# Layers written out, half subtractions around the mean, column sums behind the low pass, earlier statistics

### Which function is being tuned?

```python
def rmsnorm(x, g):                      # mean over the 2048 features
    y = x * rsqrt(mean(x * x, axis=-1) + 1e-6)
    return y * g

def first_block(x, ...):                # 256 tokens, d = 2048, two layers
    for layer in range(2):
        hn = rmsnorm(h, norm_mix_pre[layer])
        mix = gmlp_shortconv_mixer(hn, ...) if layer == 0 else dilated_attention_mixer(hn, ...)
        h = h + rmsnorm(mix, norm_mix_post[layer])
        f = square(relu(rmsnorm(h, norm_mlp_pre[layer]) @ w_up[layer])) @ w_down[layer]
        h = h + rmsnorm(f, norm_mlp_post[layer])

def second_block(x, ...):               # two layers of a hybrid of three attentions
    for layer in range(2):
        h = rms_norm(x, pre_w)
        proj = h @ w_in                 # 2048 x 5952
        ...                             # differential, sliding-window and latent attention, gated: y
        x = x + rms_norm(y @ w_out, post_w)

reference = second_block(first_block(x))   # all float32
```

### Which lines change?

The loop over the two layers of the second block is written out on all four compute engines, so that every count in it is a constant; the inner loops stay. In a passage the last conversion of a chunk is cut in two halves on ScalarE and on VectorE: ScalarE's halves lie before and after the last square, VectorE's before and after the mean (behind an MLP the last addition comes ahead of both). In the last product of a branch the column sums of the squares so far stand behind the low pass. The first product group starts its first block of `xs` on the high half alone. The statistics of the next norm are hooked into the fourth product at its units 0 and 6. The last layer's conversions for chunks that no product reads are left out.

```diff
--- before.py
+++ after.py
@@ -73,7 +73,7 @@
 SUBLN_EPS = 1e-5
 MASKED = -1e30
 NORM_GROUPS = [(0, 1), (1, 1)] + [(b, 2) for b in range(2, KB, 2)]
-STAT_AT, SPREAD_AT = 4, 12
+STAT_AT, SPREAD_AT = 0, 6
 LATE = 4
 LATENT = 4
 COLS = 3 * P
@@ -320,21 +320,30 @@
                     for part in range(2):
                         nc.tensor.matmul(whole, w_high[:, s, kt * P:(kt + 1) * P], x[:, kt, part, :],
                                          start=(kt == 0 and part == 0), stop=False)
-                pe.wait_ge(sem("square_added"), squares_post(m) + KB - 1)
-                column_sums(sum_sq[:, :], True, False)
                 pe.wait_ge(low_ready, c + 1)
                 for kt in range(KB):
                     mm = nc.tensor.matmul(whole, w_low[:, s, kt * P:(kt + 1) * P], x[:, kt, 0, :],
                                           start=False, stop=(kt == KB - 1))
                 mm.then_inc(product_done, 1)
+                pe.wait_ge(sem("square_added"), squares_post(m) + KB - 1)
+                column_sums(sum_sq[:, :], True, False)
 
             def product_first(c, n):
 
                 pe.wait_ge(high_ready, c + 3)
                 pe.wait_ge(low_ready, c + 3)
                 pe.wait_ge(summed, c - 1)
-                first_of[0] = 0
-                for kt in range(KB):
+                pe.wait_ge(sem("xs_high"), KB * n + 1)
+                for s in range(3):
+                    nc.tensor.matmul(acc[s][:, 0:TOKENS], w_high[:, s, 0:P], xs[:, 0, 0, :], start=True, stop=False,
+                                     skip_group_check=True)
+                    low_unit(s, 0, xs, False)
+                pe.wait_ge(sem("xs_ready"), KB * n + 1)
+                for s in range(3):
+                    nc.tensor.matmul(acc[s][:, TOKENS:], w_high[:, s, 0:P], xs[:, 0, 1, :], start=False, stop=False,
+                                     skip_group_check=True)
+                first_of[0] = None
+                for kt in range(1, KB):
                     pe.wait_ge(sem("xs_ready"), KB * n + kt + 1)
                     for s in range(3):
                         high_unit(s, kt, xs)
@@ -580,7 +589,7 @@
             mlp_section(C_MLP1, 96, 3, 6, 3)
 
 
-            with pe.Fori(0, LAYERS) as l:
+            for l in range(LAYERS):
                 c0, u0, o0, v0, r0 = C_LAYER2 + N_LAYER2 * l, 16 + 28 * l, 16 + 16 * l, 16 + 9 * l, 8 + 8 * l
                 rot0 = 32 + 22 * l
                 stat_post(3 + l, r0 - 1)
@@ -765,6 +774,13 @@
             def ahead(c, s, units=UNITS):
                 high(c + AHEAD, (s + AHEAD) % 4, units)
 
+            def high_half(c, part):
+
+                act.wait_ge(landed[2], (c - 2) * 4 + 16)
+                a, b = part * UNITS * P // 2, (part + 1) * UNITS * P // 2
+                nc.scalar.activation(w_high[:, 2, a:b], raw[:, 2, a:b], ACT.Copy)\
+                    .then_inc(high_ready if part else sem("high_begun"), 1)
+
             def square(src, k, s, ready):
 
                 ready()
@@ -791,18 +807,22 @@
                 nc.scalar.activation(dyn(branch, b), dyn(branch, b), ACT.Copy, scale=column(G_POST + KB * m + b))\
                     .then_inc(sem("gained"), 1)
 
-            def out_section(c0, m):
+            def out_section(c0, m, more=True):
                 def one(i, s):
                     c = c0 + 4 * i + s
-                    ahead(c, s)
+                    if more or not isinstance(i, int) or not s:
+                        ahead(c, s)
                     square(dyn(branch, 4 * i + s), squares_post(m) + 4 * i + s, s,
                            lambda: act.wait_ge(summed, c + 1))
                     gain(m, 4 * i + s)
 
                 def last(b, s):
-                    ahead(c0 + b, s)
+                    if more:
+                        high_half(c0 + b + AHEAD, 0)
                     square(acc[s][:, 0:TOKENS], squares_post(m) + b, s,
                            lambda: act.wait_ge(product_done, c0 + b + 1))
+                    if more:
+                        high_half(c0 + b + AHEAD, 1)
                     nc.scalar.activation(branch[:, b, :], acc[s][:, 0:TOKENS], ACT.Copy,
                                          scale=column(G_POST + KB * m + b)).then_inc(sem("gained"), 1)
                 with act.Fori(0, KB // 4 - 1) as i:
@@ -845,8 +865,10 @@
                         for s in range(3):
                             one(KB // 4 - 1, s)
                         c = c0 + 2 * KB * q + 2 * KB - 1
-                        ahead(c, 3)
-                        square(branch[:, KB - 1, :], squares_post(m) + KB - 1, 3, lambda: act.wait_ge(sem("down_added"), 3 * KB * (m // 2) + 3 * KB))
+                        high_half(c + AHEAD, 0)
+                        square(branch[:, KB - 1, :], squares_post(m) + KB - 1, 3,
+                               lambda: act.wait_ge(sem("down_added"), 3 * KB * (m // 2) + 3 * KB))
+                        high_half(c + AHEAD, 1)
                         gain(m, KB - 1)
                 quarter(0, True, False)
                 if after_first:
@@ -995,7 +1017,7 @@
             mlp_section(C_MLP1, 80, 3)
 
 
-            with act.Fori(0, LAYERS) as l:
+            for l in range(LAYERS):
                 c0, u0, o0, v0 = C_LAYER2 + N_LAYER2 * l, 16 + 28 * l, 16 + 16 * l, 16 + 9 * l
                 rot0, gate0, src0, done0 = 32 + 22 * l, 16 * l, 144 + 16 * l, 16 + 24 * l
                 norm_input(4 + l, c0)
@@ -1106,7 +1128,7 @@
                 copy_value(v0 + 8, v_nat)
                 copy_prob(u0 + 27, 1)
                 split_high(src0 + 15, 15, 0)
-                out_section(c + N_MLA, 4 + l)
+                out_section(c + N_MLA, 4 + l, l < LAYERS - 1)
 
 
         @block.gpsimd
@@ -1148,7 +1170,7 @@
                 root(2 * m + 1)
                 add_squares(squares_pre(m + 1))
                 root(2 * m + 2)
-            with pool.Fori(0, LAYERS) as l:
+            for l in range(LAYERS):
                 add_squares(squares_post(3 + l), 4 + 5 * l, KB - 1)
                 root(7 + 8 * l)
                 add_squares(squares_pre(4 + l))
@@ -1171,6 +1193,16 @@
             def ahead(c, s, units=UNITS):
                 low(c + AHEAD, (s + AHEAD) % 4, units)
 
+            def low_half(c, m, part):
+                if part:
+                    dve.wait_ge(high_ready, c + 1)
+                else:
+                    dve.wait_ge(sem("high_begun"), m + 1)
+                a, b = part * UNITS * P // 2, (part + 1) * UNITS * P // 2
+                op = V.tensor_tensor(w_low[:, 2, a:b], raw[:, 2, a:b], w_high[:, 2, a:b], ALU.subtract)
+                if part:
+                    op.then_inc(low_ready, 1)
+
             def sum_halves(c, s, to=None):
 
                 dve.wait_ge(product_done, c + 1)
@@ -1205,7 +1237,11 @@
             def norm(m, n, r, c):
 
 
+                if c is not None:
+                    low_half(c + 2, m, 0)
                 mean(r, D, NORM_EPS, "square_added", squares_post(m) + KB)
+                if c is not None:
+                    low_half(c + 2, m, 1)
                 dve.wait_ge(sem("spread_done"), r + 1)
                 late = []
                 for i, (b, width) in enumerate(NORM_GROUPS):
@@ -1240,18 +1276,18 @@
                 V.tensor_tensor(dyn2(inner, b, 1), source[:, s, :], dyn2(inner, b, 0), ALU.subtract)\
                     .then_inc(sem("inner_ready"), 1)
 
-            def out_section(c0):
+            def out_section(c0, more=True):
 
                 def one(i, s):
                     c = c0 + 4 * i + s
                     sum_halves(c, s, dyn(branch, 4 * i + s))
-                    ahead(c, s)
+                    if more or not isinstance(i, int) or not s:
+                        ahead(c, s)
                 with dve.Fori(0, KB // 4 - 1) as i:
                     for s in range(4):
                         one(i, s)
                 for s in range(3):
                     one(KB // 4 - 1, s)
-                ahead(c0 + KB - 1, 3)
 
             def mlp_section(c0, split0, up0):
                 def quarter(q, first, last):
@@ -1550,7 +1585,7 @@
             mlp_section(C_MLP1, 96, 64)
 
 
-            with dve.Fori(0, LAYERS) as l:
+            for l in range(LAYERS):
                 c0, u0, o0, v0, r0 = C_LAYER2 + N_LAYER2 * l, 16 + 28 * l, 16 + 16 * l, 16 + 9 * l, 8 + 8 * l
                 rot0, gate0, split0, done0, sd0 = 32 + 22 * l, 16 * l, 160 + 16 * l, 16 + 24 * l, 4 + 5 * l
                 cos0 = 32 + 18 * l
@@ -1769,7 +1804,7 @@
                 normalise(u0 + 27, 1)
                 mla_finish(3)
                 split_low(split0 + 15, 15, 0)
-                out_section(c + N_MLA)
+                out_section(c + N_MLA, l < LAYERS - 1)
             norm(NORMS - 1, None, 23, None)
 
 
```

### Where does the old version spend its time?

One profiled execution on the slowest core, in us unless ns is written; L12 is line 12 of the kernel. 1 busy time (PEld: TensorE's weight loads), 2 busy tenths in 40 slices (PEclk: granted clock), 3 DMA queues, 4 the chain that ended last, 5 costly groups with the idle time before them and its releaser, 6 DMA issues.

```text
span 3152.6 us, 49092 instructions
## 1 busy us (share of the span) xinstructions
PE 3044.8 (97%) x17700; PEld 2671.2 (85%) x17700; DVE 2197.7 (70%) x2924; ACT 1463.9 (46%) x1840; POOL 284.7 (9%) x191
## 2 busy tenths in 40 slices
PE   8999999999999899999999999999899999999997
PEld 7888888888888788888888888888788878788886
DVE  6776765667666687766757666666879755889665
ACT  5334534334334555545434333345556544656443
POOL 0003300000001300014000000004100004100003
PEclk9999999999999999999999999999899999999999
DMA  6555455455555444444555555555344434344434
GB/s 233 186 186 187 160 187 187 174 202 191 192 187 187 160 151 169 173 162 145 200 188 190 192 190 186 187 188 185 122 174 159 157 124 175 135 175 150 156 136 172
DMA packets 76567, 548.41 MB, mean 174 GB/s; under 512 B 8480, under 2 KB 8992, under 8 KB 10656
## 3 DMA queue, kind: packets, MB, share of 16 engines
q1 hardware_dynamic: 76448, 546.81, 48.1%
HBM read 544.68 MB, written 2.10 MB: 173 GB/s over the span
## 4 chain that ended last, share of the span: by engine, by line
PE 39%; DVE 7%; issue 5%; ACT 1%; DVEq 1%; DMA 0%; POOL 0%; ACTq 0%; POOLq 0%; SPq 0%
PE acc L287 24%; PE acc L294 12%; DVE w_low L1168 2%; PE acc L710 1%; PE score L405 1%; DVE y L1177 1%; DVE prob L1322 1%; DVE small L1326 1%; DMA raw<-stream 0%; PE acc L717 0%; PE extra L382 0%; ACT swapped L867 0%; ACT w_high L762 0%; DVE prob L1342 0%; DVE score L1215 0%
## 5 line engine op out<-in xcount | busy, mean ns | idle before, releaser
L762 ACT ACTIVATE w_high<-raw 128x2048 fp32r<-128x2048 f32 x514 | 980.8, 1908 | 1118.6 <-DMA raw<-stream 1117.7
L287 PE MATMUL acc<-xs,w_high 128*128 128x512 f32 x4962 | 1264.7, 400 | 33.5 <-DVE xs L1201 12.4
L1168 DVE TENSOR_TENSOR w_low<-raw,w_high 128x2048 fp32r<-128x2048 f32 x514 | 1174.5, 2285 | 118.2 <-ACT w_high L762 114.2
L287 PEld LDWEIGHTS acc<-xs,w_high 128*128 128x128 f32 x4962 | 921.3, 191 | 227.3 <-issue 16.2
L287 PE MATMUL acc<-inner,w_high 128*128 128x512 f32 x2976 | 715.0, 392 | 2.8 <-DVE inner L1240 2.8
L294 PE MATMUL acc<-xs,w_low 128*128 128x256 f32 x4962 | 685.1, 284 | 0.0
L294 PEld LDWEIGHTS acc<-xs,w_low 128*128 128x128 f32 x4962 | 657.4, 192 | 23.7
L287 PEld LDWEIGHTS acc<-inner,w_high 128*128 128x128 f32 x2976 | 547.5, 189 | 109.7 <-DVE inner L1240 3.7
L1177 DVE TENSOR_REDUCE y<-acc 128x256 f32<-128x512 f32 x406 | 280.1, 690 | 495.5 <-PE acc L294 494.3
L294 PEld LDWEIGHTS acc<-inner,w_low 128*128 128x128 f32 x2976 | 381.4, 191 | 14.6
L294 PE MATMUL acc<-inner,w_low 128*128 128x256 f32 x2976 | 385.8, 283 | 0.0
(11 more groups left out here) (157 smaller groups left out, 1348.8 us busy)
## 6 DMA issues: line engine op xcount, KB each, us to landing
raw<-stream SPq DMA_DIRECT2D x514, 1024.0 KB, 4.8
h<-x_t SPq DMA_DIRECT2D x4, 512.0 KB, 7.8
out<-h SPq DMA_DIRECT2D x4, 512.0 KB, 2.6
raw<-stream SPq DMA_DIRECT2D x2, 512.0 KB, 6.8
consts<-tables SPq DMA_DIRECT2D x1, 960.0 KB, 16.6
branch<-w_spatial SPq DMA_DIRECT2D x1, 512.0 KB, 17.3
branch<-b_spatial SPq DMA_DIRECT2D x1, 512.0 KB, 18.1
prob_t<-lambdas SPq DMA_DIRECT2D x1, 256.0 KB, 18.2
```

What stands on the lines that cost most here:

```text
L287: nc.tensor.matmul(acc[s][:, :], w_high[:, s, kt * P:(kt + 1) * P], x[:, kt, :, :], start=(kt == first_of[0]), stop=False, skip_group_chec ...
L762: nc.scalar.activation(w_high[:, s, 0:units * P], raw[:, s, 0:units * P], ACT.Copy)\
L1168: V.tensor_tensor(w_low[:, s, 0:units * P], raw[:, s, 0:units * P], w_high[:, s, 0:units * P], ALU.subtract).then_inc(low_ready, 1)
```

### How fast was the old version?

| What | Value |
|---|---|
| time, median of 3 runs | 3153.7 us (3151.75 to 3155.3) |
| the profiled execution's own time | 3154.36 us |
| its span in the profile | 3152.6 us |
| granted TensorE clock, mean | 0.984 of full speed |
| PE busy | 3044.8 us (97%) |
| DVE busy / ACT busy / POOL busy | 2197.7 (70%) / 1463.9 (46%) / 284.7 us (9%) |
| subtraction to `w_low`, one whole chunk (DVE) | 2285 ns, 514 times |
| copy to `w_high`, one whole chunk (ACT) | 1908 ns, 514 times |
| square of the last block in the last passage (ACT) | 0.38 us |
| four column-sum matmuls in the last passage (PE) | 0.61 us |
| TensorE's waits for POOL's root, ahead of a spread | 13.3 us, 8 times |
| TensorE's waits for ACT's `w_high` ahead of a high pass | 12.4 us, 5 times, longest 3.1 us |
| issue in the chain that ended last | 5% of the span |

### What was expected?

The prediction took TensorE (97% busy) to bound the kernel; 5.7 + 7.6 + 3.7 = 17 us for earlier means plus 3 us for earlier statistics gave 20 us less, 3134 us, range 3127 to 3141.

### Faster or slower?

Change in run time: -1.1%.

The changed kernel took 3119.36 us (median of 4 runs, 3114.68 to 3120.72) against 3152.72 us before: ratio 0.9892, 95% interval 0.9877 to 0.9907, 33.4 us less. The forecast was 3134 us. The span of the profile went from 3152.6 to 3118.1 us, the mean granted clock from 0.984 to 0.989, the instructions from 49092 to 48135.

The account below looks back on a forecast made before the run.

Parts of the forecast that it names:

- TensorE bounds, and the change acts where it stands still: Whole kernel: TensorE is 97% busy and stands still mainly in six passages waiting for a norm's mean, root and spread.
- The mean waits for a whole subtraction on VectorE; with halves it comes 17 us earlier over six passages: Six passages: 1.9 us each at 1, 3, 6; 3.8 us twice behind an MLP; 3.7 us at the loop's return.
- That the 17 us pass on to the first step on `h`: Behind the six means: the 17 us gained there were counted in full in the 20 us total.
- 0.8 was forecast: Last low pass of a branch: it ends 0.8 us late because the column sums precede it.
- That writing out the layers saves only what the loop's return costs: Loop over two layers: only 1.66 us of issue at its return was counted, within 3.7 us for that passage.
- the row of the return: Profile row for the passage at the loop's return: mean at 2669.5 instead of 2673.20, with 1.66 us of issue.
- way to a slower kernel: Written-out layers: one in four of 136 products loses 1.5 us on issue, adding 51 us: 3185 us; slower: 0.02.
- Early statistics, 3 us: Behind five passages: a shorter chain to the next high half cuts TensorE's 3.12 us wait, 0.6 us each.
- The first product on the high half brings nothing, as VectorE's chain of additions and splits paces the group: First product behind a passage: three extra short matmuls, start about 0.5 us earlier, no gain because VectorE's chain paces it.

### Why was the prediction right in direction and too small?

The forecast was 3134 us (3127 to 3141); 3119.36 us were measured, 33.4 us less than before instead of 20. The main cause of the gain is that TensorE stands still less at the ends of the branches, in the six passages where it waits for a norm's mean (VectorE), root (GpSimd) and spread: in and behind these lie 27.5 of the 34.5 us by which the profile's span is shorter. The parts of the change, undone one at a time, cost: writing out the two hybrid layers 11.9 us (a part of it in the passages), the half subtractions around the mean 8.9 us and the early statistics of the next norm 5.2 us. The place of the column sums (1.0 us) and the early first product (0.5 us) can't be told from nothing, as the runs of one kernel differ by up to 6 us. The five add up to 27.5 us of the 33.4; the other 6 us were not isolated. That some parts cover for each other is likely but not shown. Part of the rest may lie at the last passage: its first step came 1.95 us earlier, where VectorE makes no conversion any more, and no run put that one back.

The sum of the prediction was 17 us for earlier means, 3 us for the earlier statistics behind them and nothing for the rest. The traces have 17.3 us at the means, of which 15.6 reach the first step on `h` (VectorE's scaling of the branch). 9.0 us more are gained from there to VectorE's first reduction of a next product, and 9.9 us behind that. So the six means were sized right; what was missed lies behind them.

**TensorE bounds, and the change acts where it stands still: right.** It is 97% busy before and after.

**The mean waits for a whole subtraction on VectorE; with halves it comes 17 us earlier over six passages: right.** The means came 1.9, 3.7, 1.8, 4.2, 3.6 and 2.1 us earlier, 17.3 us in all. With the conversion put back in one piece, and the column sums left behind the low pass, the means of the first and third passage came 2.0 us later, those behind an MLP 3.4 and 3.7 us later, and the kernel took 3128.26 us, 8.9 us more.

**That the 17 us pass on to the first step on `h`: not quite.** Only 15.6 us did. In the three passages behind an output projection that still have a conversion of weights, the second half subtraction starts ahead of GpSimd's root, which then takes 1.62 us instead of 0.70. That is 2.8 us in all, of which a part is made up elsewhere: behind the second MLP TensorE's spread of the root takes 0.71 us instead of 1.22, at a granted clock of 1.00 instead of 0.50. The longer root is also why the moved column sums, which do end the low pass 1.1 us earlier (0.8 was forecast), brought only 1.0 us in the end: with the sums put back ahead of the low pass, the root started ahead of the subtraction and took 0.70 us.

**That writing out the layers saves only what the loop's return costs: this is the step that failed most.** The sum held the 1.66 us of issue at the one return and nothing for the rest of the layers. Measured, writing out the layers is worth 9.4 us alone in the kernel before, and 11.9 us come back when only the loop is put back into the changed kernel. That trace is 10.1 us longer: 2.0 us lie up to the first step behind the return, where TensorE's last sums wait 2.24 us on issue. Another 1.4 lie behind the second MLP, where the root falls behind the half subtraction and takes 1.64 us. From the first step to the fourth reduction behind these two passages 2.4 us are lost (first step to next mean 22.4 us with the loop kept, 21.6 us without), and 4.5 us inside the layers, less 0.2 elsewhere. There each window head takes 14.18 us with the loop, and 13.86 us in the first layer and 13.95 us in the second without it. That the register instructions which compute the counts are the cause is read from the traces: one of them takes 88 ns with the loop and 55 ns without, about 1000 fewer instructions run, and two steps on VectorE with such waits between them lie 0.70 us apart with the loop, and 0.55 us (first layer) and 0.64 us (second) without. No run isolated them. The inner loops still compute their part of the counts; what went is the layer's part. The prediction read the row of the return as the whole price of the loop, where it was one visible piece of it. Its way to a slower kernel, that straight code would stall on issue, did not appear: behind the passages the first layer got 5.5 us faster and the second 1.6 us. The first of these figures is rough, as kernels that do not differ in that stretch measured up to 2.9 us apart there. The Trainium skill, Runtime: NRT & Kernel Launch, Instruction fetch mechanics, says that straight code is fetched ahead and that a taken branch out of the window costs a fetch; by that the straight layers should not stall, and the issue time at the return agrees. The 0.2 to 0.3 us for each head are another matter, as no branch of the layer loop is taken there.

**Early statistics, 3 us: right in mechanism, too small.** Put back from units 0 and 6 of the fourth product to units 4 and 12, they cost 5.2 us. TensorE's wait for `w_high` behind the passage fell from 3.12 to 1.48 us in the hybrid layers (2.88 us with the late statistics put back, so 1.4 us of it are theirs), from 2.81 to 1.43 behind the first MLP and from 1.67 to 0.29 behind the first two output projections. What the forecast left out is the clock. Behind this wait of 3 us the granted clock fell to 0.50 (1.2 GHz) before, and with the late statistics put back to 0.66 on the mean of 5 us; in the changed kernel it stays at 1.00 (2.4 GHz) there. It does fall right behind a passage in both kernels, but less in the changed one: 0.70 instead of 0.53 on the mean of the 11 us behind the second MLP. Over the whole span the mean went from 0.984 to 0.989. An estimate from these two (the missing share times the span): 50 us of full clock were missing before and 34 us after, so the clock is worth at most 16 us, and less by what of it fell into waits. It is no further part of the gain but a share of each of the others, and no run isolated it.

**The first product on the high half brings nothing, as VectorE's chain of additions and splits paces the group: right, as far as the runs can tell.** With the first group started on both halves at once again the kernel took 3119.88 us, though the group started 0.52 us later.

### What carries over to other kernels?

A short operation that the whole chip waits for (here a mean of 0.16 us) should not stand behind a long one on its engine: cut the long one so that a piece fits into the time that is waited anyway. When a change writes out a loop, look for counts computed from its variable in the whole body, not only at the return, and price the body: here it was worth 9.4 us where the return showed 1.66. When waits shorten, look at TensorE's clock behind them too, and at which engine now runs beside which.

### What did the runs show of the hardware?

**GpSimd's small power operation against VectorE's subtraction.** The operation on 128x2 elements takes 0.69 to 0.70 us in all 24 instances before. In the changed kernel it takes 1.62 us in the three passages where a subtraction of two SBUF tensors (1.22 us) had begun ahead of it, and 0.70 us where it began 0.04 us ahead of the subtraction; the subtraction took 1.23 us there. The addition of squares on GpSimd shows the same: 2.54 us beside whole subtractions of 2.29 us, and 0.74 us at the end of the last layer, where the changed kernel makes no more of them. The Trainium skill, SBUF — State Buffer, has this in Who interferes with whom: a VectorE instruction with two SBUF inputs contends with a GpSimd instruction that reads SBUF, the shared port pair is an exclusive lock, and the order of issue decides who is held up. For GpSimd as the later one the traces agree: 2644.97 + 1.22 is 2646.19, and the operation ended at 2646.74, 0.55 us behind that. For VectorE as the later one they show no hold: 1.23 us for the subtraction that began 0.04 us behind the root, as for one with no root beside it.

**Waits on computed counts.** The same step on VectorE, with waits ahead of it, follows its predecessor after 0.70 us where the counts are computed from the layer and the head, and after 0.55 us (first layer) or 0.64 us (second) where they are computed from the head alone. The register instruction of one of these waits takes 88 ns in the one case and 55 ns in the other (medians). Why the second layer gains less, and how much falls on each wait, was not isolated.
